# Gate blocks reordered around the attention transposes and value products of a hybrid decoder layer

## Chip, cores and metric

The kernel runs on one core of one Trainium2 chip. The metric is the device time of one execution in microseconds. Three runs of the kernel before gave 1137.96 us as the median (1137.63 to 1139.33).

## What is computed

One decoder layer in float32 on 256 tokens of width 1024. Cut to what matters:

```python
h = rms_norm(x, attn_norm_g)
z = h @ w_in                       # one projection, split into latents, queries, keys, gates
y_a = mla_branch(c_q, c_kv, k_pe)  # 8 heads, causal: q, k (64 + 32 rotary), v from low-rank latents
y_b = dsa_branch(q_b, k_b, v_b, q_idx, k_idx, w_idx)   # each query keeps its 64 best keys by an index score
merged = sigmoid(gate_a) * (y_a @ w_branch_mla) + sigmoid(gate_b) * (y_b @ w_branch_dsa)
x = x + merged @ w_out
x = x + moe_ffn(rms_norm(x))       # top 4 of 32 experts, clamped SwiGLU
return rms_norm(x, final_norm_g)
```

## The kernel before

Each engine runs its own program, written out in order by hand; semaphores join them. SyncE (SP) issues all weight loads from one queue, each behind a wait for its slot of on-chip memory to be free.

**Front.** The input is transposed and normalised into `hT`, then multiplied with units of `w_in` of 512 columns. The 2048 gate columns are computed apart from that, as 16 gate blocks: `gate_block` on PE is eight products in the source, which stand in the profile as 16 matmul records, of 128x128 weights by 256 columns into one of two banks (`ZB`), and ScalarE's `gate_evac` copies the bank to `sgT` (L1009). A gate block depends on little, so the source places gate blocks wherever PE is to be given work. PE and ScalarE follow the same written order of blocks, and block n waits for the copy of block n - 2.

**MLA up-projections.** For each of the two token tiles PE computes queries (two banks) and keys with values (two banks). ScalarE copies the queries out in two instructions (L1041, L1042) and the keys in two (L1046); `up_a` counts these, four for a tile, so `up_a` 6 means that the queries of both tiles are there and `up_a` 8 that the keys are there too. VectorE copies the values (L1306). GpSimd then rotates the rotary part of `q_ml` in place: four products (L1534 to L1537) and one sum (L1538), after `pool.wait_ge(up_a, 8)`. PE meanwhile runs two gate blocks, waits for the rotation (`ml_rot`) and transposes all heads of q and k: eight groups of four transposes (L535), which ScalarE (L1052) and VectorE (L1310) copy out in turn.

**Attention.** Twelve batches b = 0 to 11, four score blocks each: 0 to 5 are MLA, 6 to 11 the sparse branch. The body of the loop on PE is: the scores of the next batch (L573 or L585), the value products of the batch before (`values`, L718, for b up to 6; `pair_values`, L731, at b = 8 and 10), one gate block for b up to 10, and `turn_probs(b)`, four transposes of the probabilities (L535). On VectorE: `masked(b + 1)` scales, masks and finds the maximum (L1324 to L1332), `normalised(b)` divides by the sum (L1339, L1340) and releases `turn_probs(b)`, and then one part of the key selection (`next(parts)`). On ScalarE: the exponentials of batch b + 1 (L1059), at some batches the copy of finished outputs (`out_of`, L1069), the copy of the gate block, and the copy of the turned probabilities (L1080), which releases the value products of batch b. At b = 6 the value products are those of batch 5, at b = 8 those of batches 6 and 7, at b = 10 those of 8 and 9.

**Selection.** `topk()` is a generator of six parts, three for each token tile: three rounds of MAX8 and MATCH_REPLACE (L1267, L1269), three more, and the last two with the mask (L1274 to L1282). The first tile's three parts run ahead of the value copies; parts 4, 5 and 6 run in b = 0, 1 and 2. The mask of the second tile is first used at b = 8.

**Behind it.** Branch and output projections, routing, and then a loop over the experts, whose weights stream through twelve slots of 2 MB. The slots share their memory with the buffers of the front. The loads of the first expert units wait for steps of the front: for instance `load_gate_up(0, 1)` for `s_mx` 7 and for the value products of batch 5 (`pv_ps` 6).

Of the kernel before, what the change touches and what calls it, by code (L numbers as in the profile page):

```python
# [67 lines left out]

GATES_IDX = (2,)
GATES_ATT = (0, 1, 2, 3, 4, 5, 6, 7, 8, 9, 10)  # L70


CONST = {"ident": P, "ones": P, "slot": P, "before": P, "causal": P, "invfreq": ROPE // 2}
# [20 lines left out]
def build(nc, x, positions, attn_norm_g, w_in, mla_q_norm_g, mla_w_uq, mla_kv_norm_g, mla_w_ukv,  # L94
# [4 lines left out]
    with ctx:  # L99
# [3 lines left out]
        def sem(name):  # L103
            return ctx.enter_context(nc.semaphore(name))
# [155 lines left out]
        up_a = sem("up_a")  # L260
# [80 lines left out]
        def unit3(n, cols=BLK):  # L341
            return unit(n)[:, 0:KC * cols].rearrange("p (c n) -> p c n", c=KC)
# [9 lines left out]
        def landed_front(eng, n):  # L352

            eng.wait_ge(raw_in[n % RING], 16 * (n // RING + 1) + EXTRA[n % RING])
# [37 lines left out]
        def stepper(eng, signal):  # L392

            n = [0]

            def step(ins):
                n[0] += 1
                ins.then_inc(signal, 1)
                eng.wait_ge(signal, n[0])
            return step  # L400
# [127 lines left out]
        def _(pe):  # L528
            def gemm(o, lhs, rhs, n, start=True):
                for c in range(n):  # L530
                    mm = pe.matmul(o, lhs(c), rhs(c), start=start and c == 0, stop=c == n - 1)  # L531
                return mm

            def turned(o, src):
                return pe.transpose(o, src, ident)  # L535
# [33 lines left out]
            def scores(b):  # L569
                t, heads = BATCHES[b]  # L570
                w = P * (t + 1)
                for m, h in enumerate(heads):
                    mm = pe.matmul(SB[b % 2][:, m * w:(m + 1) * w], qmT[:, h, t * P:(t + 1) * P], kmT[:, h, 0:w],  # L573
                                   start=True, stop=True)
                mm.then_inc(s_ps, 1)
# [28 lines left out]
            def gate_block():  # L604

                nonlocal g_n
                n = U_G + g_n // 4
                if g_n % 4 == 0:
                    landed_front(pe, n)
                if g_n >= 2:  # L610
                    pe.wait_ge(g_ok, g_n - 1)
                else:
                    pe.wait_ge(z_ok, 7 + g_n)
                a = (g_n % 4) * P
                mm = gemm(ZB[g_n % 2][:, 0:TOKENS], lambda c: unit3(n)[:, c, a:a + P], lambda c: hT[:, c, :], KC)
                mm.then_inc(g_ps, 1)
                g_n += 1
# [55 lines left out]
                    mm = gemm(VB[j][:, :], lambda c: c_kvT[:, at], lambda c: up_kv[:, j * BLK:(j + 1) * BLK], 1)  # L673
                mm.then_inc(up_ps, 1)
            gate_block()
            gate_block()

            pe.wait_ge(ml_rot, 1)
            pe.wait_ge(c_ok, 2)
# [1 line left out]
            for j in range(4):  # L681
                for i, (src, out_ok) in enumerate(((q_ml, mq_ok), (k_ml, mk_ok))):
                    if j >= 2:
                        pe.wait_ge(out_ok, j - 1)
                    for h in (2 * j, 2 * j + 1):
                        for t in range(TT):
                            a = (h % 2) * TOKENS + t * P
                            tr = turned(TURN[(2 * j + i) % 4][0:QK, a:a + P], src[:, t, h, :])
                    tr.then_inc(mT_ps, 1)
            pe.wait_ge(mq_ok, 4)  # L690
            pe.wait_ge(mk_ok, 4)

            def scores_of(b):
                if b >= 2:
                    pe.wait_ge(s_mx, b - 1)
                if b < 6:
                    scores(b)
                else:
                    pe.wait_ge(s_mx, b)
                    pair_scores(b - 6, SB, s_ps)  # L700
# [40 lines left out]
            for b in range(12):  # L741
                if b < 6 or b in (7, 9):
                    scores_of(b + 1)
                if 0 < b < 7:
                    values(b - 1)
                elif b in (8, 10):
                    pair_values(b - 2)
                if b in GATES_ATT:
                    gate_block()
                turn_probs(b)  # L750

# [218 lines left out]
        def _(act):  # L970
# [35 lines left out]
            def gate_evac():  # L1006
                nonlocal g_n
                act.wait_ge(g_ps, g_n + 1)
                act.copy(sgT[:, g_n % KC, g_n // KC, :], ZB[g_n % 2][:, 0:TOKENS]).then_inc(g_ok, 1)  # L1009
                g_n += 1  # L1010
# [35 lines left out]
                    act.activation(k_ml[:, t, 4 * j:4 * j + 4, 0:NOPE], src[:, :, 0:NOPE], ACT.Copy,  # L1046
                                   scale=stat[:, 13 + t:14 + t]).then_inc(up_a, 1)
            gate_evac()
            gate_evac()
            for j in range(4):  # L1050
                act.wait_ge(mT_ps, 2 * j + 1)
                act.copy(qmT[:, 2 * j:2 * j + 2, :].rearrange("p h t -> p (h t)"), TURN[2 * j % 4][0:QK, :]).then_inc(mq_ok, 1)  # L1052

            def exps(b):
                t, heads = (BATCHES + PAIR_BATCHES)[b]
                w = P * (t + 1)
                act.wait_ge(s_mx, b + 1)
                for m in range(len(heads)):
                    ex = act.activation(prob[:, b % 2, m * w:(m + 1) * w], prob[:, b % 2, m * w:(m + 1) * w], ACT.Exp,  # L1059
                                        bias=mx[:, b % 2, m:m + 1], accum_out=den[:, b % 2, m:m + 1])  # L1060
                ex.then_inc(p_ex, 1)
# [10 lines left out]
            for b in range(12):  # L1072
                if b < 11:
                    exps(b + 1)
                if b:
                    out_of(b - 1)
                if b in GATES_ATT:
                    gate_evac()
                act.wait_ge(pT_ps, b + 1)
                act.copy(probT[:, b % 2, :], TB[b % 2][:, :]).then_inc(pT_ok, 1)  # L1080
# [88 lines left out]
        def _(dve):  # L1169
# [128 lines left out]
            parts = topk()  # L1298
            for _ in range(3):
                next(parts)  # L1300
            for t in range(TT):
                dve.wait_ge(up_ps, 2 * t + 2)
                dve.wait_ge(up_a, 4 * t + 4)
                for j in range(2):
                    src = VB[j][:, :].rearrange("p (h d) -> p h d", h=4)
                    dve.tensor_scalar(v_ml[:, t, 4 * j:4 * j + 4, :], src[:, :, NOPE:NOPE + V_DIM],  # L1306
                                      stat[:, 13 + t:14 + t], None, ALU.mult).then_inc(up_d, 1)
            for j in range(4):
                dve.wait_ge(mT_ps, 2 * j + 2)
                dve.tensor_copy(kmT[:, 2 * j:2 * j + 2, :].rearrange("p h t -> p (h t)"), TURN[(2 * j + 1) % 4][0:QK, :]).then_inc(mk_ok, 1)  # L1310
# [212 lines left out]
        @block.gpsimd  # L1523
        def _(pool):
            step = stepper(pool, pool_step)

            def rotate(view, heads, half, every):
                ta, tb = (x[:, :, 0:heads, 0:2 * half] for x in (ropc, ropd))
                shape = [P, TT, heads, half]
                cos = trig[:, 0, :, 0:16:every].unsqueeze(2).to_broadcast(shape)  # L1530
                sin = trig[:, 1, :, 0:16:every].unsqueeze(2).to_broadcast(shape)
                neg = nsin[:, :, 0:16:every].unsqueeze(2).to_broadcast(shape)
                x1, x2 = view[:, :, :, 0:half], view[:, :, :, half:2 * half]
                pool.tensor_tensor(ta[:, :, :, 0:half], x1, cos, ALU.mult)  # L1534
                pool.tensor_tensor(ta[:, :, :, half:2 * half], x2, cos, ALU.mult)
                pool.tensor_tensor(tb[:, :, :, 0:half], x2, neg, ALU.mult)
                step(pool.tensor_tensor(tb[:, :, :, half:2 * half], x1, sin, ALU.mult))  # L1537
                return pool.tensor_tensor(view, ta, tb, ALU.add)  # L1538


            pool.wait_ge(nsin_ok, 1)
            pool.wait_ge(z_ok, 6)
            step(rotate(z_qb[:, :, :].rearrange("p t (h d) -> p t h d", h=HEADS)[:, :, :, 0:ROT], HEADS, ROT // 2, 2))
            step(rotate(z_kv[:, :, 0:HD].unsqueeze(2)[:, :, :, 0:ROT], 1, ROT // 2, 2))
            pool.wait_ge(qi_ps, 3)
            for t in range(TT):
                last = pool.tensor_copy(kk[:, t, :, :], z_kv[:, t, 0:HD].unsqueeze(1).to_broadcast([P, 2, HD]))
            last.then_inc(qb_rot, 1)

            pool.wait_ge(z_ok, 8)  # L1550
            pool.wait_ge(c_sq, 1)
            pool.wait_ge(idx_ac, 6)
            step(rotate(z_ml[:, :, Q_LORA + KV_LORA:C_QB].unsqueeze(2), 1, ROPE // 2, 1))
            for t in range(TT):
                last = pool.tensor_copy(k_ml[:, t, :, NOPE:QK],
                                        z_ml[:, t, Q_LORA + KV_LORA:C_QB].unsqueeze(1).to_broadcast([P, HEADS, ROPE]))
            step(last)
            pool.wait_ge(up_a, 8)
            rotate(q_ml[:, :, :, NOPE:QK], HEADS, ROPE // 2, 1).then_inc(ml_rot, 1)


# [19 lines left out]
```

## Time and profile before

| | |
|---|---|
| median of three runs | 1137.96 us |
| the profiled execution | 1137.86 us |
| its span in the profile | 1136.1 us |
| PE busy | 1085.6 us (96%) |
| VectorE busy | 279.3 us (25%) |
| ScalarE busy | 163.5 us (14%) |
| GpSimd busy | 10.2 us (1%) |
| read from memory | 429.92 MB, 379 GB/s over the span |

The profiled execution's own time is 1.76 us over its span. Busy shares are means over stages that differ: attention lies between 96 and 162 us, the branch and output projections follow, and the expert loop runs from 232 us to the end. "PE L535" in a row is a group of PE's instructions at source line 535; a bracket at the end of a row gives the engine's idle time ahead of it and what ended it. The ends of matmuls are modelled and overlap the next start, so on PE the distance between two starts is the measure.

### The profile page before, as it was taken

The page shows a single profiled execution, that of the slowest core. Times are in us where ns is not written, and L with a number is a line of the kernel's source. Part 1 is how long each engine was busy: PE and PEld are TensorE (multiplying, and loading weights), DVE is VectorE, ACT ScalarE, POOL GpSimd, SP SyncE. Part 2 cuts the span into 40 slices and gives each one's busy share as a digit, 9 for nine tenths or more (in the row PEclk, how much of TensorE's full clock was granted, in tenths as well). Part 3 has the DMA queues.
Part 4 walks back from the last instruction along what each step waited for, and adds up shares of the span by engine and source line. Part 5 has one row for each costly group of instructions (what it writes and reads, how often), then busy time and mean ns, then how long its engine had stood idle before and what let it go on. Part 6 is the DMA issues. An engine that isn't in the chain of part 4 may idle for free.

```text
span 1136.1 us, 13139 instructions
## 1 busy us (share of the span) xinstructions
PE 1085.6 (96%) x5066; PEld 466.2 (41%) x5066; DVE 279.3 (25%) x663; ACT 163.5 (14%) x341; POOL 10.2 (1%) x28
## 2 busy tenths in 40 slices
PE   7999999999999999999999999999999999999996
PEld 5578777634333333333333333333333333333332
DVE  2056532322222222222222222222211111111123
ACT  2144440210000000101001010000000000000002
POOL 0101000000000000000000000000000000000000
PEclk9999999999999999999999999999999999999999
DMA  9813643878999999999999999999999999999994
GB/s 320 326 75 148 266 179 140 349 306 372 430 431 431 432 432 432 430 431 433 432 430 432 432 430 432 431 432 430 432 432 432 430 432 432 430 432 431 432 430 195
DMA packets 43410, 431.23 MB, mean 380 GB/s; under 512 B 5824, under 2 KB 8256, under 8 KB 18784
## 3 DMA queue, kind: packets, MB, share of 16 engines
q1 hardware_dynamic: 43392, 430.99, 90.2%
q8 instruction: 12, 0.20, 0.1%
q14 instruction: 6, 0.05, 0.0%
HBM read 429.92 MB, written 1.05 MB: 379 GB/s over the span
## 4 chain that ended last, share of the span: by engine, by line
PE 63%; DMA 22%; SPq 11%; DVE 2%; issue 1%; ACT 1%; another core or an unknown queue 0%; DVEq 0%; ACTq 0%
PE bank L894 24%; DMA raw<-in_w_gate_up 22%; PE bank L910 12%; PE bank L531 7%; SPq L441 7%; PE bank L535 5%; PE bank L564 4%; PE bank L833 3%; SPq L444 3%; PE bank L866 3%; PE bank L780 2%; PE bank L585 1%; PE bank L798 0%; DMA x_res<-in_x 0%; PE bank L876 0%
## 5 line engine op out<-in xcount | busy, mean ns | idle before, releaser
L894 PE MATMUL bank<-raw,xT 128*64 128x512 f32 x2048 | 462.0, 597 | 27.3 <-DMA raw<-in_w_gate_up 25.9
L894 PEld LDWEIGHTS bank<-raw,xT 128*64 128x64 f32 x2048 | 140.1, 137 | 321.0 <-issue 256.4
L910 PE MATMUL bank<-raw,actT 128*64 128x512 f32 x1024 | 232.3, 595 | 0.0
L1469 DVE COPY ev_gu<-bank 128x512 f32<-128x512 f32 x32 | 22.1, 691 | 497.9 <-PE bank L894 497.9
L910 PEld LDWEIGHTS bank<-raw,actT 128*64 128x64 f32 x1024 | 71.0, 137 | 131.7 <-issue 124.5
L1462 DVE TENSOR_TENSOR gub<-bank,bias_gu 128x512 f32<-128x512 f32 x64 | 43.9, 686 | 169.9 <-PE bank L535 169.9
L1129 ACT COPY ev_gu<-bank 128x512 f32<-128x512 f32 x32 | 18.7, 585 | 390.9 <-PE bank L894 390.9
L866 PE MATMUL bank<-ev,gated 64*128 64x512 f32 x256 | 63.6, 615 | 1.2 <-ACT ev L1139 0.8
L833 PE MATMUL bank<-x_res,onehot 128*64 128x512 f32 x264 | 62.3, 592 | 0.0
L531 PE MATMUL bank<-hT,front_raw 128*128 128x256 f32 x256 | 58.9, 383 | 0.0
L531 PEld LDWEIGHTS bank<-hT,front_raw 128*128 128x128 f32 x256 | 47.5, 190 | 9.5 <-issue 3.7
L564 PE MATMUL bank<-front_raw,hT 128*128 128x512 f32 (+2 forms) x128 | 46.4, 525 | 1.1 <-DVE hT L1201 1.1
L535 PEld LDWEIGHTS bank<-cst,ev_gu 128*128 128x128 f32 x256 | 33.9, 210 | 25.9 <-issue 25.9
L1134 ACT ACTIVATE ev_gu<-gub 128x512 f32<-128x512 f32 x32 | 20.2, 631 | 155.1 <-DVE gub L1471 155.1
L535 PE MATMUL bank<-cst,ev_gu 128*128 128x128 f32 x256 | 40.2, 301 | 0.0
L866 PEld LDWEIGHTS bank<-ev,gated 64*128 64x128 f32 x256 | 22.1, 186 | 41.7 <-issue 41.0
L833 PEld LDWEIGHTS bank<-x_res,onehot 128*64 128x64 f32 x264 | 19.0, 137 | 37.2 <-issue 37.0
L564 PEld LDWEIGHTS bank<-front_raw,hT 128*128 128x128 f32 x128 | 25.0, 201 | 20.5 <-issue 20.4
L1139 ACT COPY ev<-bank 128x512 f32<-128x512 f32 x32 | 18.8, 586 | 82.9 <-PE bank L910 82.9
L1113 ACT COPY ev<-bank 128x512 f32<-128x512 f32 x33 | 19.3, 585 | 66.6 <-PE bank L833 66.6
L1122 ACT COPY gated<-bank 128x256 f32<-128x256 f32 x32 | 11.9, 372 | 113.4 <-PE bank L535 113.4
L1485 DVE TENSOR_TENSOR actT<-gub,ev_gu 128x512 f32<-128x512 f32 x32 | 22.1, 691 | 24.3 <-PE bank L910 24.3
(235 smaller groups left out, 574.1 us busy)
## 6 DMA issues: line engine op xcount, KB each, us to landing
raw<-in_w_gate_up SPq DMA_DIRECT2D x128, 2048.0 KB, 43.0
raw<-in_w_down SPq DMA_DIRECT2D x64, 2048.0 KB, 45.8
front_raw<-in_w_in SPq DMA_DIRECT2D x6, 2048.0 KB, 13.6
front_raw<-in_w_out SPq DMA_DIRECT2D x2, 2048.0 KB, 9.6
front_raw<-in_w_branch_mla SPq DMA_DIRECT2D x1, 2048.0 KB, 7.7
front_raw<-in_w_branch_dsa SPq DMA_DIRECT2D x1, 2048.0 KB, 7.7
front_raw<-in_w_in SPq DMA_DIRECT2D x1, 1664.0 KB, 16.3
x_res<-in_x SPq DMA_DIRECT2D x2, 512.0 KB, 4.5
```

The lines of the kernel that those rows point to most:

```text
L441: sp.dma_start(raw[:, slot, :], w_gu_v[e, u // 2, :, u % 2 * UNIT:(u % 2 + 1) * UNIT]).then_inc(raw_in[slot], 16)
L444: sp.dma_start(raw[:, slot, :], w_dn_v[e, u]).then_inc(raw_in[slot], 16)
L531: mm = pe.matmul(o, lhs(c), rhs(c), start=start and c == 0, stop=c == n - 1)
L535: return pe.transpose(o, src, ident)
L564: mm = pe.matmul(ZB[t][:, 0:w], hT[:, c, t * P:(t + 1) * P], unit3(n, w)[:, c, :], start=c == 0, stop=c == KC - 1)
L780: mm = pe.matmul(B[2 * t + n][:, :], mT[:, c, t * P:(t + 1) * P], unit3(U_WO + n)[:, c, :], start=c == 0, stop=c == KC - 1)
L833: mm = pe.matmul(PREP[half * SLOTS:(half + 1) * SLOTS, :], onehot[:, t, :], xs[:, t, half * BLK:(half + 1) * BLK], start=t == 0, stop=t == ...
L866: mm = pe.matmul(ACC[2 * t + half][:, :], scat[rows, t * P:(t + 1) * P], ev[rows, :], start=False, stop=True, skip_group_check=True)
L894: mm = pe.matmul(GU[pair][half * SLOTS:(half + 1) * SLOTS, :], xT[:, c, b, :], w[:, at:at + BLK], start=u == 0 and k == 0, stop=last and k ...
L910: mm = pe.matmul(DN[half * SLOTS:(half + 1) * SLOTS, :], actT[:, c, u, :], w[:, at:at + BLK], start=u == 0 and c == 0, stop=u == DN_UNITS ...
L1462: dve.tensor_tensor(gub[:, pair, :].rearrange("p (j s) -> p j s", s=SLOTS), GU[pair][:, :].rearrange("p (j s) -> p j s", s=SLOTS), bias_gu ...
L1469: dve.tensor_copy(ev_gu[:, 1, :], GU[1][:, :]).then_inc(lin_ev, 1)
```

## The change

Four edits. (1) Of the two gate blocks between the up-projections and the q and k transposes, the second goes behind the transposes on PE, and its copy behind the q copies on ScalarE. (2) At b = 6, 8 and 10 the gate block goes ahead of the value products, with its copy ahead of `out_of` on ScalarE. (3) One more selection part runs ahead of the k copies on VectorE, so b = 0 runs part 5, b = 1 part 6, and b = 2 none. (4) GpSimd's rotation of `q_ml` waits for `up_a` 6 in place of 8. The number of gate blocks stays 16.

```diff
+GATES_FIRST = (6, 8, 10)
...
             gate_block()
-            gate_block()
...
                     tr.then_inc(mT_ps, 1)
+            gate_block()
             pe.wait_ge(mq_ok, 4)
...
                     scores_of(b + 1)
+                if b in GATES_FIRST:
+                    gate_block()
                 if 0 < b < 7:
                     values(b - 1)
                 elif b in (8, 10):
                     pair_values(b - 2)
-                if b in GATES_ATT:
+                if b in GATES_ATT and b not in GATES_FIRST:
                     gate_block()
                 turn_probs(b)
...
             gate_evac()
-            gate_evac()
...
                 act.copy(qmT[:, 2 * j:2 * j + 2, :].rearrange("p h t -> p (h t)"), TURN[2 * j % 4][0:QK, :]).then_inc(mq_ok, 1)
+
+            gate_evac()
...
                     exps(b + 1)
+                if b in GATES_FIRST:
+                    gate_evac()
                 if b:
                     out_of(b - 1)
-                if b in GATES_ATT:
+                if b in GATES_ATT and b not in GATES_FIRST:
                     gate_evac()
...
+            next(parts)
             for j in range(4):
                 dve.wait_ge(mT_ps, 2 * j + 2)
...
-            pool.wait_ge(up_a, 8)
+            pool.wait_ge(up_a, 6)
             rotate(q_ml[:, :, :, NOPE:QK], HEADS, ROPE // 2, 1).then_inc(ml_rot, 1)
```

## Rows read from the trace of the kernel before

**Rows 1.** Windows: stretch, its us, engines' busy us (count), PEclk, DMA share, GB/s.
```profile
120.00:188.00 68.00, 65.98 (x354) 54.30 (x353) 24.86 (x52) 23.23 (x60) 0.00 (x0) 1.00 0.38 152
...
250.50:254.00 3.50, 3.40 (x14) 2.44 (x12) 1.19 (x3) 0.59 (x1) 0.00 (x0) 0.57 1.00 426
254.00:264.00 10.00, 8.68 (x42) 3.58 (x44) 3.48 (x7) 0.04 (x1) 0.00 (x0) 0.98 0.67 259
...
260.00:1115.00 855.00, 827.79 (x3878) 294.43 (x3874) 178.75 (x370) 85.16 (x154) 0.00 (x0) 1.00 1.01 431
```

**Rows 2.** Chain that ended last, in order of time: start us, us, what.
```profile
251.13 2.78 PE bank L535 x12
...
274.43 1.65 PE bank L535 x12
...
1049.82 49.49 DMA raw<-in_w_gate_up
```

**Rows 3.** Timeline of PE, 84 to 98 us: start us, us, instructions.
```profile
84.81 7.07 PE L531 MATMUL bank<-hT,front_raw 128*128 128x256 f32 x32
91.72 0.60 PE L535 MATMUL bank<-cst,q_ml 128*96 128x128 f32 x4
...
94.77 0.60 PE L535 MATMUL bank<-cst,area_p 128*96 128x128 f32 x4
96.20 2.02 PE L573 MATMUL bank<-area_k,x1T 96*128 96x128 f32 x16 [0.83 <-ACT x1T L1052]
```

**Rows 4.** Timeline of VectorE, ScalarE and PE, 101 to 120 us.
```profile
101.52 0.42 DVE L1267 MAX8 top<-score 128x8 f32<-128x256 f32 x1
...
104.47 0.42 DVE L1327 TENSOR_SCALAR area_p<-bank 128x256 f32<-128x256 f32 x1
...
109.24 3.72 PE L531 MATMUL bank<-hT,front_raw 128*128 128x256 f32 x16
...
111.53 0.51 ACT L1059 ACTIVATE area_p<-area_p,mx 128x256 f32<-128x256 f32 x1 [3.05 <-DVE mx L1332]
111.59 0.69 DVE L1340 TENSOR_TENSOR area_p<-area_p,den 128x512 f32<-128x512 f32 x1
...
112.20 0.42 DVE L1267 MAX8 top<-work 128x8 f32<-128x256 f32 x1
...
112.80 0.60 PE L535 MATMUL bank<-cst,area_p 128*128 128x128 f32 x4
...
113.44 0.58 ACT L1080 COPY area_p<-bank 128x512 f32<-128x512 f32 x1
...
114.19 0.66 PE L718 MATMUL bank<-area_p,v_ml 128*64 128x128 f32 x8
...
114.78 3.72 PE L531 MATMUL bank<-hT,front_raw 128*128 128x256 f32 x16
...
116.84 0.42 DVE L1327 TENSOR_SCALAR area_p<-bank 128x256 f32<-128x256 f32 x1
...
119.36 0.65 PE L535 MATMUL bank<-cst,area_p 128*128 128x128 f32 x4 [0.86 <-DVE area_p L1340]
```

**Rows 5.** Timeline of PE, 130 to 133 us.
```profile
130.73 0.60 PE L535 MATMUL bank<-cst,area_p 128*128 128x128 f32 x4
132.00 0.66 PE L718 MATMUL bank<-area_p,v_ml 128*64 128x128 f32 x8 [0.67 <-ACT area_p L1080]
```

**Rows 6.** Timeline of ScalarE, GpSimd and VectorE, 83 to 93 us.
```profile
83.88 0.47 ACT L1042 ACTIVATE q_ml<-bank,stat 128x256 f32<-128x256 f32 x1
...
85.01 0.84 ACT L1046 ACTIVATE area_p<-bank,stat 128x256 f32<-128x256 f32 x2 [0.67 <-PE bank L531]
...
85.99 0.73 POOL L1534 TENSOR_TENSOR ropc<-q_ml,trig 128x256 f32<-128x256 f32 x1 [11.84 <-ACT area_p L1046]
...
88.86 1.26 POOL L1538 TENSOR_TENSOR q_ml<-ropc,ropd 128x512 f32<-128x512 f32 x1
...
92.79 0.69 DVE L1310 COPY area_k<-bank 96x512 f32<-96x512 f32 x1 [5.96 <-PE bank L535]
```

## Prediction, written before the result

> **What bounds the kernel now.** I read the windows first. From 260 to 1115 us the DMA share is 1.01 at 431 GB/s; between 120 and 188 us it is 0.38 [rows 1]. So three quarters of the kernel is one unbroken weight stream, and the chain of waits ends on it: its last DMA step is a load of 49.49 us [rows 2]. Nothing in this change touches that stretch. What the change can move is when the stream starts. In 254 to 264 us the DMA share is still 0.67 [rows 1]: slots are missing there, and slots are freed by PE finishing its steps. PE is busy 65.98 of 68.00 us in 120 to 188, so ahead of the stream PE's order sets the clock, and a microsecond taken from PE's path before 188 us should come off the end one for one. The question is how much PE really waits in the edited stretch. The PE timeline shows four kinds of wait: 0.83 us ahead of the first scores [rows 3], 0.86 us at 119.36 for VectorE [rows 4], and 0.67 us three times, at b = 6, 8 and 10, for ScalarE's copy [rows 5]. All I can win by filling is of that size, 3.7 us by the idle times, plus what starts earlier.
>
> **Edit 4 and edit 1, up to the first scores.** The second pair of query copies ends at 83.88 + 0.47 = 84.35; GpSimd started at 85.99 because it waited for the keys too [rows 6]. ScalarE's copy of the keys ended at 85.01 + 0.84 = 85.85, 0.14 us ahead of that, so with `up_a` 6 I put the start at 84.35 + 0.14 = 84.49. The rotation took 85.99 to 88.86 + 1.26 = 90.12, 4.13 us, so it now ends at 88.62. On PE two gate blocks filled 84.81 to 91.72, 3.46 us each, and hid the rotation wholly [rows 3]. With one of them PE is free at 88.27 and the transposes start at 88.70 (0.08 for the signal, an estimate from neighbouring starts): 3.02 us earlier. Now add the moved block. The eight transpose groups are 3.05 / 7 = 0.44 us apart, so they take 3.49; the gate block then takes 3.56 when a different product follows (109.24 to 112.80, [rows 4]). The scores start at 88.70 + 3.49 + 0.02 + 3.56 = 95.77 against 96.20: 0.43 us earlier. The moved block hides the copies that cost 0.83 us, and it hides its own copy too: ScalarE has nothing to do there until the first maxima. If the cover were gone the 0.83 would return.
>
> **Edit 3, ahead of the loop.** VectorE was idle for 5.96 us up to 92.79, that is from 86.83 [rows 6]. Part 4 takes 101.52 to 104.47 = 2.95 us [rows 4], so it ends at 89.78, when the first group of k transposes is just ready (88.70 + 1.07 = 89.77, by 91.72 to 92.79). It costs nothing in front.
>
> **Edit 3, in the loop.** This is where I expect the edit to disappoint. The stall at 119.36 is the only one of b = 0 to 4: the gate block from 114.78 would be over at 118.34, so start to start it costs 1.02 us [rows 4]. Removing 2.95 us of VectorE's work looks like more than enough. But the parts slide: b = 0 now runs part 5 (as long as part 4) and b = 1 runs part 6, which takes 112.20 to 116.84 = 4.64 us and formerly lay in b = 2 [rows 4]. So batch 2's probabilities come later by 4.64 - 2.95 = 1.69 us and earlier by 0.43: the product that ended at 111.59 + 0.69 = 112.28 ends at 113.54, and the transposes of batch 2 start at 113.59. PE would be there at 112.80 - 0.43 = 112.37. A new stall of 1.22 us takes the place of the old one. And a second small one follows: ScalarE's exponentials, formerly at 111.53, start at 112.79, and ScalarE was back to back from there to its copy at 113.44; the copy now starts at 114.70 and ends at 115.28. The value products, which started at 114.19, start at 115.34, 1.15 later. From there PE needs 0.59 + 3.56 to the next transposes: 119.49 against 119.36. VectorE has no selection left and is ready by then (masking batch 4 and normalising batch 3 took from 116.84 to just ahead of 119.36, 2.5 us; from the scores, out about 1.5 us behind 113.59, they end near 117.6). So behind b = 3 the kernel stands 0.13 us later than before, and edits 1, 3 and 4 together give nothing. Bounds: with no second stall and no new first one it would be 0.43 + 1.02 = 1.45 us earlier; with the second stall doubled, 0.5 us later. I take 0.13 later because each start in it is a row plus a shift.
>
> **Edit 2.** At b = 6 the transposes of batch 5 start at 130.73 and take 0.44; the value products start at 132.00 [rows 5]. That is 0.83 us of hole, of which the profile counts 0.67 as idle. The gate block fits: its bank was copied a block ago, and the copy of the probabilities (0.58 us, as in [rows 4]) is done long before the block of 3.56 us is over. The same holds at b = 8 and b = 10, three in all. For each I take 0.80 us, between the counted 0.67 and the full 0.83: 2.4 us. Bounds 2.0 and 2.5. Queued behind: on ScalarE the output copy at b = 6 and 8 now sits ahead of the copy of the turned probabilities and may delay it by 0.1 us, which nobody needs for two batches. On SP, the load of the second expert unit waits for the value products of batch 5, which end some 3 us later; the queue is 0.62 idle in this stretch [rows 1] and the unit is used at 232 us, so nothing.
>
> **Sum.** -0.13 + 2.4 = 2.3 us earlier at 160 us, carried to the end by PE's order and the stream. The profiled execution took 1137.86 us (span 1136.1 plus 1.76), so 1135.6 us. It lies 0.1 us from the median of the runs, so I leave it.
>
> **Rivals.** *A, the selection part pays.* For it: the row at 119.36 names VectorE, and VectorE is nearly without a gap from 97 us. If part 6 in b = 1 makes no stall, the gain is 0.43 + 1.02 + 2.4 = 3.85 us: 1134.0. Against it: part 6 is 1.69 us longer than the part it replaces and PE had only 0.5 us of room there.
>
> *B, the rotation is held by the selection.* Edits 3 and 4 put VectorE's part 4 (86.83 to 89.78) beside GpSimd's rotation (84.49 to 88.62); before, VectorE was idle for most of it. If VectorE keeps GpSimd out of memory while the part runs, the last two operations of the rotation (a quarter of 4.13 - 1.26, 0.72 us, and 1.26 us [rows 6]) start at 89.78, it ends at 91.76, and the transposes, the scores and all behind them come 3.1 us later than in my sum: 0.8 us later than before, 1138.7. The kernel is slower from a rotation that ends 2.3 us late. No row of this trace has the two side by side, so the cost lies between 0 and 3.1; I take 0, since the first product ran 0.73 us [rows 6] while VectorE was copying values and the rotation as a whole kept a steady pace. On this the Trainium skill, "SBUF — State Buffer", section "Who interferes with whom", says that a VectorE instruction with at most one SBUF input, outside the two-port modes, does not contend with GpSimd, while one with two inputs or in such a mode can block it fully. By that rule MAX8 and MATCH_REPLACE leave the rotation alone and the sum stands; by the lock it would be B.
>
> *C, the clock.* In 250.5 to 254 us the granted clock is 0.57 on the mean [rows 1], so most of that stretch ran at the lower level, and twelve transposes take 2.78 us where the next item's take 1.65 [rows 2]: 1.1 us on the path just ahead of the stream. If the shifted program is spared it, 1134.5; if the new stall of 1.22 us at 113 us brings such a stretch of its own, 1136.7. Against: PE stood still 0.86 us at 119 [rows 4], and the windows behind it show a clock of 1.00 [rows 1].
>
> **Chances.** Forecast 0.60 (own range 1135.0 to 1136.4, from the bounds of edit 2 and the second stall), A 0.13, B 0.09, C 0.18, equally to both sides. The range runs from 1133.8, just past A, to 1137.9; only B and stray runs lie outside. A measurement can tell some 0.2% (2.3 us) from nothing, and my forecast sits on that line. Faster by more: half the forecast, A, half of C, 0.50. Within: 0.46. Slower: 0.04, as even B stays within 0.2%.
>
> **What would show it.** Right: transposes of q at about 88.7, first scores at 95.8; PE waiting 1.0 to 1.3 us for VectorE's L1340 ahead of batch 2's transposes near 113.6 and some 0.3 us for ScalarE's L1080 behind them; no wait at batch 3; no idle time at L718 and L731 for b = 6, 8 and 10, and their batches 0.8 us shorter. Wrong: POOL operations longer or apart (B), no stall at batch 2 (A), another length of the 0.57 stretch (C), or a DMA share under 1 behind 262 us.

## The result, and the profile after

The changed kernel took 1137.15 us (median of 19 runs, 1132.94 to 1138.42); the kernel before took 1138.84 us beside it (19 runs, 1135.55 to 1141.23). The ratio of the two is 0.9979, 95% interval 0.9969 to 0.9988: 2.4 us faster (0.0021 of 1138.84, interval 1.4 to 3.5 us), where 2.3 us were forecast; the two medians lie only 1.7 us apart. The predicted 1135.6 us is 1.5 us under the new median, because the kernel before came out 0.9 us higher over 19 runs than over the first three, and because the medians moved 0.6 us less than forecast; times scatter (last section). The new median is inside the full range of the prediction and 0.75 us outside the forecast's own 1135.0 to 1136.4.

The profiled executions differ by only 1.0 us in span (1136.1 and 1135.1). Why they understate the change is seen as soon as a common place is taken as zero. ScalarE's second copy of the second tile's queries starts at 83.88 us before [rows 6] and at 85.63 us after, although nothing ahead of it was changed: by the chain of waits PE's second unit of the input projection ends at 34.40 us in this execution and at 32.64 in the one of before, so the 1.75 us were lost by then. From that copy to the first MLA branch product it is 75.13 us before (83.88 to 159.01) and 72.48 us after (85.63 to 158.11). So 2.65 us went away inside the stretch, and this "stretch" is the measure of all experiments below.

PE's timeline of the changed kernel (start us, us, instructions, and in brackets the idle time ahead and what ended it), which answers to [rows 3 to 5]:

```profile
90.44 0.64 PE L536 MATMUL bank<-cst,q_ml 128*96 128x128 f32 x4 [0.26 <-POOL q_ml L1545]
...
93.97 3.62 PE L532 MATMUL bank<-hT,front_raw 128*128 128x256 f32 x16
97.43 1.95 PE L574 MATMUL bank<-area_k,x1T 96*128 96x128 f32 x16
...
108.85 1.03 PE L574 MATMUL bank<-area_k,x1T 96*128 96x256 f32 x4
109.81 0.66 PE L719 MATMUL bank<-area_p,v_ml 128*64 128x128 f32 x8
110.40 3.72 PE L532 MATMUL bank<-hT,front_raw 128*128 128x256 f32 x16
115.18 0.66 PE L536 MATMUL bank<-cst,area_p 128*128 128x128 f32 x4 [1.07 <-DVE area_p L1347]
115.67 1.03 PE L574 MATMUL bank<-area_k,x1T 96*128 96x256 f32 x4
116.74 0.66 PE L719 MATMUL bank<-area_p,v_ml 128*64 128x128 f32 x8
117.33 3.72 PE L532 MATMUL bank<-hT,front_raw 128*128 128x256 f32 x16
120.88 0.60 PE L536 MATMUL bank<-cst,area_p 128*128 128x128 f32 x4
...
132.19 0.60 PE L536 MATMUL bank<-cst,area_p 128*128 128x128 f32 x4
132.63 3.62 PE L532 MATMUL bank<-hT,front_raw 128*128 128x256 f32 x16
136.18 0.66 PE L719 MATMUL bank<-area_p,v_ml 128*64 128x128 f32 x8
136.76 0.66 PE L536 MATMUL bank<-cst,area_p 128*128 128x128 f32 x4
...
158.11 1.89 PE L532 MATMUL bank<-mlaT,front_raw 128*128 128x256 f32 x8
```

Only two waits are left in the whole stretch: 0.26 us for the rotation and 1.07 us for VectorE, now at batch 2 (115.18) and no longer at batch 3 (120.88 has no bracket). At b = 6 the gate block (132.63) follows the transposes at once and the value products (136.18) have no wait. Less 1.75 us these starts are 88.69 for the first transposes (88.70 was forecast), 95.68 for the first scores (95.77), 113.43 for the transposes of batch 2 (113.59) and 119.13 for those of batch 3 (119.49).

The stream behind it is what it was. Windows of the changed kernel (columns as in [rows 1]), and two rows of its chain of waits, which answer to [rows 2]:

```profile
85.00:158.00 73.00, 71.64 (x417) 57.79 (x415) 41.24 (x101) 32.72 (x100) 4.06 (x5) 1.00 0.48 184
250.00:252.00 2.00, 2.00 (x10) 1.83 (x10) 0.66 (x1) 0.00 (x0) 0.00 (x0) 0.55 1.02 434
252.00:254.00 2.00, 1.01 (x5) 0.61 (x3) 1.41 (x4) 0.63 (x1) 0.00 (x0) 0.59 1.01 434
260.00:1115.00 855.00, 827.42 (x3876) 294.58 (x3874) 178.80 (x370) 85.54 (x155) 0.00 (x0) 1.00 1.01 431
```
```profile
250.24 2.78 PE bank L536 x12
...
1048.89 49.48 DMA raw<-in_w_gate_up
```

The DMA share is 1.01 at 431 GB/s as before, and the slow stretch of 250 to 254 us is there again (granted clock 0.55 and 0.59; twelve transposes take 2.78 us). PE is 0.90 us ahead of the trace of before at the branch products (158.11 against 159.01), 0.89 ahead at the slow transposes (250.24 against 251.13), and the last load of the chain is 0.93 ahead (1048.89 against 1049.82). The shift arrives whole.

### The profile page after: what moved, and what is told of

Read it like the earlier page. It is cut to its first block, busy times and chain, and to the rows that moved or that the text cites. A ratio compares the mean times of both kernels' runs of the same rounds, so it can differ in the third digit from the quotient of the medians.

```text
span 1135.1 us, 13140 instructions
## 1 busy us (share of the span) xinstructions
PE 1087.4 (96%) x5066; PEld 467.8 (41%) x5066; DVE 279.4 (25%) x663; ACT 163.9 (14%) x341; POOL 10.2 (1%) x28
## 4 chain that ended last, share of the span: by engine, by line
PE 63%; DMA 22%; SPq 11%; DVE 2%; issue 1%; ACT 1%; POOL 0%; another core or an unknown queue 0%; POOLq 0%; DVEq 0%; ACTq 0%
PE bank L897 24%; DMA raw<-in_w_gate_up 22%; PE bank L913 12%; SPq L442 7%; PE bank L532 7%; PE bank L536 5%; PE bank L565 4%; PE bank L836 3%; SPq L445 3%; PE bank L869 3%; PE bank L783 2%; PE bank L586 1%; PE bank L801 0%; DMA x_res<-in_x 0%; PE bank L879 0%
```

## Experiments

Four of these kernels (the value products' gate blocks alone, the changed kernel without them, the selection part alone, the rotation that waits for the keys) ran only once each. Of them only the traces are used, and not the times.

**The value products' gate blocks alone.** Edits 1, 3 and 4 are undone:

```diff
+            gate_block()
             gate_block()
...
                     tr.then_inc(mT_ps, 1)
-            gate_block()
...
-            next(parts)
             for j in range(4):
...
-            pool.wait_ge(up_a, 6)
+            pool.wait_ge(up_a, 8)
```

> Only the gate blocks at b = 6, 8 and 10 go ahead of the value products; the rest is as before. Measure: the stretch from ScalarE's second-tile copy of the queries (L1042 of the kernel before) to the first MLA branch product, 75.13 us before and 72.48 us in the changed kernel. Theory (three holes of 0.8 us on PE, independent of the other edits): 75.13 - 2.4 = 72.7, with the stall of 0.86 us at batch 3 still there. Rival (the holes only close because the selection part was moved and VectorE is ahead): 75.1.

The stretch was 72.76 us: 2.37 us of the change's 2.65 come from this edit alone, 0.79 us a place. PE's waits ahead of the first scores and at batch 3 were both still there, and no others:

```profile
95.79 2.02 PE L574 MATMUL bank<-area_k,x1T 96*128 96x128 f32 x16 [0.82 <-ACT x1T L1055]
...
118.95 0.66 PE L536 MATMUL bank<-cst,area_p 128*128 128x128 f32 x4 [0.86 <-DVE area_p L1345]
```

The rival falls: the holes close with the selection left where it was.

**The changed kernel without it.**

```diff
-GATES_FIRST = (6, 8, 10)
+GATES_FIRST = ()
```

> The changed kernel with its gate blocks at b = 6, 8 and 10 back behind the value products. Theory: waits of 0.67 us for ScalarE's copy are back three times, stretch 72.48 + 2.4 = 74.9, so the other three edits together are worth only 0.2 to 0.3 us. Rival (the moved selection part carries the gain): 73.5 or less.

The stretch was 74.85 us, 2.37 us above the changed kernel, the same amount from the other side. The three waits are back. PE's timeline of this kernel:

```profile
114.87 0.66 PE L536 MATMUL bank<-cst,area_p 128*128 128x128 f32 x4 [1.06 <-DVE area_p L1347]
133.16 0.66 PE L719 MATMUL bank<-area_p,v_ml 128*64 128x128 f32 x8 [0.67 <-ACT area_p L1086]
143.73 1.08 PE L732 MATMUL bank<-area_p,sq 128*64 128x512 f32 x4 [0.68 <-ACT area_p L1086]
154.72 1.08 PE L732 MATMUL bank<-area_p,sq 128*64 128x256 f32 x8 [0.67 <-ACT area_p L1086]
```

The brackets count 0.67 us each, 2.0 in all, but 2.37 us are lost: the start-to-start hole is larger than the idle time, since the modelled end of a matmul overlaps the next start. The other three edits together are worth 75.13 - 74.85 = 0.28 us.

**The selection part alone**, in the kernel before:

```diff
+            next(parts)
             for j in range(4):
                 dve.wait_ge(mT_ps, 2 * j + 2)
```

> The kernel before with only the selection part moved ahead of the k copies. Theory (the longest part slides into b = 1, where PE has half a microsecond of room): the stall at batch 3 goes, one of about 1.2 us comes at batch 2 and a small one behind it; stretch 75.13 + 0.3 = 75.4, no gain. Rival A (less VectorE work in the loop pays): the stall of 0.86 us goes and none comes, 74.1.

The stretch was 75.44 us, 0.31 us longer than before, although VectorE has 2.95 us less to do inside the loop. The wait at batch 3 was gone and one of 1.07 us stood at batch 2:

```profile
115.59 0.66 PE L536 MATMUL bank<-cst,area_p 128*128 128x128 f32 x4 [1.07 <-DVE area_p L1346]
```

This decides against rival A.

**The changed kernel without the selection part.**

```diff
-            next(parts)
             for j in range(4):
```

> The changed kernel without the extra selection part ahead of the k copies (parts 4, 5, 6 in b = 0, 1, 2 as before). Theory: PE waits 0.86 us at batch 3 again but not at batch 2, stretch 72.48 - 0.3 = 72.2, time 0.3 us below the changed kernel, not measurable. Rival A (the selection part pays): stretch 73.5 or more, a microsecond slower than the changed kernel.

The stretch was 72.14 us, 0.34 us shorter than in the changed kernel, with the wait of 0.85 us back at batch 3 and none at batch 2. This kernel is 2.99 us under the one of before (75.13), 2.37 of them from edit 2, so edits 1 and 4 together are worth 0.62 us, and edit 3 takes 0.34 of that away again. Median 1136.54 us (12 runs) beside 1136.99 us for the changed kernel, ratios to before 0.9972 and 0.9973: the times can't tell them apart, as expected, and the traces can.

**Part 6 left where it was.** If the stall comes from the long part sliding into b = 1, it is enough to leave b = 1 empty:

```diff
                 normalised(b)
-                next(parts, None)
+                if b != 1:
+                    next(parts, None)
```

> The changed kernel, with part 6 of the selection left at b = 2 (b = 1 runs none). Theory: neither stall exists, PE is never late for VectorE in b = 0 to 5: stretch 72.48 - 1.3 = 71.2, time 1.3 us below the changed kernel and 3.7 us below the kernel before. Rival (the stall at batch 2 hides another wait, such as ScalarE's copies): stretch 72 or more.

PE's timeline of this kernel:

```profile
89.53 0.64 PE L536 MATMUL bank<-cst,q_ml 128*96 128x128 f32 x4 [0.27 <-POOL q_ml L1546]
...
107.50 0.60 PE L536 MATMUL bank<-cst,area_p 128*128 128x128 f32 x4
...
113.04 0.60 PE L536 MATMUL bank<-cst,area_p 128*128 128x128 f32 x4
...
118.58 0.63 PE L536 MATMUL bank<-cst,area_p 128*128 128x128 f32 x4
```

Behind 89.53 no row up to the branch products has a bracket, and the transposes of batches 1, 2 and 3 are 5.54 us apart, which is PE's own work. The stretch was 71.12 us: 1.36 us less than the changed kernel and 4.01 us less than before. The rival, another wait behind the stall (72 us or more), falls. The median was 1134.61 us (6 runs) against 1140.22 us for before in the same session, ratio 0.9958, interval 0.9942 to 0.9973. It beats both kernels in the medians; against the changed kernel (0.9973, interval 0.9960 to 0.9985) the intervals of the times overlap, and it is the trace that shows the 1.36 us.

**The rotation waits for the keys again.**

```diff
-            pool.wait_ge(up_a, 6)
+            pool.wait_ge(up_a, 8)
```

> The changed kernel with the rotation waiting for up_a 8 again. Theory: the rotation starts about 1.5 us later, PE waits for it 1.8 us instead of 0.4, first scores and everything behind them 1.4 us later: stretch 73.9. The rotation then lies wholly beside VectorE's selection part; its operations stay at 0.73 and 1.26 us if the two do not hold each other. Rival B (VectorE holds GpSimd): operations longer or apart, stretch 75 or more.

The stretch was 73.96 us, 1.48 us above the changed kernel, and PE waited 1.76 us for the rotation in place of 0.26. The earlier start is worth its whole length, since the one gate block that edit 1 leaves there no longer covers the rotation. Edit 1 and edit 4 alone, each in the kernel before, were not run. Operations two to four now lie beside VectorE's selection part (88.61 to 91.51), and the fifth for most of its length. Timelines of this kernel, GpSimd and then VectorE:

```profile
87.85 0.73 POOL L1541 TENSOR_TENSOR ropc<-q_ml,trig 128x256 f32<-128x256 f32 x1 [11.85 <-ACT area_p L1049]
88.54 0.73 POOL L1542 TENSOR_TENSOR ropc<-q_ml,trig 128x256 f32<-128x256 f32 x1
89.23 0.73 POOL L1543 TENSOR_TENSOR ropd<-q_ml,nsin 128x256 f32<-128x256 f32 x1
89.92 0.73 POOL L1544 TENSOR_TENSOR ropd<-q_ml,trig 128x256 f32<-128x256 f32 x1
90.73 1.26 POOL L1545 TENSOR_TENSOR q_ml<-ropc,ropd 128x512 f32<-128x512 f32 x1
...
88.61 0.41 DVE L1273 MAX8 top<-score 128x8 f32<-128x256 f32 x1
89.06 0.09 DVE L1275 MATCH_VALUE_LOAD work<-top,score 128x8 f32 x1
89.13 0.41 DVE L1275 MATCH_REPLACE8 work<-top,score 128x256 f32<-128x256 f32 x1
...
91.10 0.41 DVE L1275 MATCH_REPLACE8 work<-top,work 128x256 f32<-128x256 f32 x1
```

0.73 and 1.26 us, 0.69 us apart, are the durations of [rows 6], where VectorE was idle for most of it. MAX8 and MATCH_REPLACE keep their 0.41 to 0.43 us too. Rival B falls. The Trainium skill, "SBUF — State Buffer", section "Who interferes with whom", has it that a VectorE instruction with at most one SBUF input, outside the two-port modes, does not contend with GpSimd; the two timelines agree with that.

**More work on PE ahead of the stream.** The result of the added products is not used:

```diff
+            stay_warm(18)
             project(0, 0)
```

> The changed kernel with 18 idle matmuls of 0.116 us (2.1 us) on PE ahead of the output projection, their result unused. Theory (PE's order ahead of the weight stream is carried to the end one for one): 2.1 us above the changed kernel, both in the span behind this place and in the time. Rival (the stream is bound by memory alone and takes up shifts ahead of it): 0 to 1 us.

The dose was twice what I meant: each of the 18 products is two matmuls in the records, so 4.2 us were added and not 2.1:

```profile
186.01 4.18 PE L801 MATMUL bank<-cst 128*128 128x128 f32 x36
```

From the first branch product to the first expert product it was 76.85 us against 72.84 in the changed kernel, 4.01 us more. From there to the end of the span it was 903.08 us, against 904.15 in the changed kernel's trace and 902.92 in its second one, whose clock around the first expert's turn was 1.00 as in this run (it was 0.90 in the first; last section). The median rose from 1136.99 to 1142.29 us, 5.3 us, with a scatter of 5.8 us between runs. In the traces the stream gave nothing back, so the rival falls; that the median rose by a microsecond more than was added I can't separate from the scatter.

**The changed kernel a second time**, as the measure of that session:

> The changed kernel unaltered, as the measure for the runs beside it. 2.0 to 2.8 us below the kernel before; stretch from ScalarE's second-tile query copy to the first MLA branch product 72.5 us.

The stretch was 72.46 us, 0.02 us from the first trace; 1136.99 us, ratio 0.9973. Unlike whole times, the stretch repeats in these two traces to a few hundredths.

## Why the prediction came out as it did

- **PE's order ahead of the stream decides, and the end follows one for one.** Right: 0.90 us at the branch products was 0.93 us at the last load, and the added 4.0 us came through.
- **Edits 1 and 4, 0.43 us to the first scores.** The scores came 11.80 us behind the query copy against 12.32: 0.52 us. The transposes were right to 0.01 us; the moved block took 3.46 us, the value of [rows 3], and not 3.56. (The prediction speaks of four kinds of wait and lists three; its 3.7 us are the sum of the three.)
- **Edit 3 trades one stall for another.** Right in mechanism: the stall is at batch 2 (1.07 us in the bracket, 1.23 us start to start, 1.22 forecast), and the selection part alone costs 0.31 us.
- **The second stall and the term of +0.13 us.** This is the step that was mis-sized. The value products of batch 2 were to start 1.75 us behind the transposes and started 1.56 us behind (115.18 to 116.74), where 1.39 is the distance without a wait (112.80 to 114.19 before). So of the 0.36 us forecast as a second stall 0.17 came, and the expected sign, a wait of some 0.3 us for ScalarE's copy, is not there: no row shows one. I had read ScalarE as back to back over the 1.91 us from its exponentials to its copy [rows 4]; in the changed kernel that took 1.72 us. The difference lies between the last two starts, the gate block's copy and the copy of the probabilities: 0.44 us before, 0.26 after (rows below). The row ahead, from the output copy to the gate block's copy, took 0.47 and 0.46. In the kernel before the copy of the probabilities had waited for PE's transposes, behind whose start it came by 0.64 us (112.80 to 113.44); with PE late it comes by 0.91 us (115.18 to 116.09), straight behind the gate block's copy. The rest of the 0.41 us between the forecast's 0.13 us of loss and the measured 0.28 us of gain are the 0.09 us ahead of the first scores and two steps of 0.07 and 0.06 us: a group on PE that starts behind a wait takes that much longer to the next start (first scores 1.86 us before, 1.79 after; transposes of batch 3 0.50 us before, 0.44 after). The kernel before, on the same stretch of ScalarE:

```profile
113.00 0.37 ACT L1009 COPY sgT<-bank 128x256 f32<-128x256 f32 x1
```

ScalarE's timeline of the changed kernel:

```profile
114.37 0.51 ACT L1063 ACTIVATE area_p<-area_p,mx 128x256 f32<-128x256 f32 x1 [4.73 <-DVE mx L1339]
...
115.37 0.56 ACT L1073 COPY mlaT<-bank 128x512 f32<-128x512 f32 x1
115.83 0.37 ACT L1012 COPY sgT<-bank 128x256 f32<-128x256 f32 x1
116.09 0.59 ACT L1086 COPY area_p<-bank 128x512 f32<-128x512 f32 x1
```

- **Edit 2, three times 0.80 us.** 0.79 us each. Right, and right to take the distance of starts above the counted idle time.
- **Rival C, the clock.** The half that put a slow stretch behind the new stall falls: from 85 to 158 us the clock is 1.00. The other half, that the change spares the slow stretch at 250 us, falls too: it stood in the first trace of the changed kernel and not in the second. That the clock moves whole microseconds is true, but from run to run of one program.
- **The sum.** 2.3 us forecast, 2.65 us in the traces, 2.4 us in the times. That 2.3 and 2.4 lie so close is in part luck: the interval of the times spans some 2 us, and the traces show the forecast 0.4 us short, all of it in the term of +0.13 us.

## What to carry to other kernels

Here PE, which works nearly all the time, gained only from its own waits: count them start to start, and ask of each block that is moved whether it fills one. Moving work out of a loop did not help, because it shifted the pieces behind it, so that the longest landed where there was least room: check each iteration's slack against its own piece. Against the kernel with the selection left alone (72.14 us), moving the part lost 0.34 us, and moving it with one iteration left empty gained 1.02 us. For changes of a few tenths of a percent compare a stretch between two instructions of one trace, which repeated to 0.02 us in two traces, and not whole times, which scattered over 5.5 us.

## What the runs showed of the hardware

A part of the scatter goes with TensorE's clock. In a trace a stretch at the lower of its two levels appears or not, with the same program. Windows over the same times of four traces: the kernel before, the changed kernel's first trace, its second one, and the value gate blocks alone:

```profile
0.00:16.00 16.00, 8.92 (x36) 8.04 (x37) 6.15 (x25) 5.46 (x9) 0.20 (x4) 0.89 0.94 288
215.00:235.00 20.00, 18.44 (x132) 13.79 (x132) 9.09 (x47) 5.00 (x10) 0.00 (x0) 1.00 0.56 216
245.00:262.00 17.00, 15.57 (x64) 7.23 (x62) 5.36 (x10) 3.06 (x4) 0.00 (x0) 0.90 0.81 328
```
```profile
0.00:16.00 16.00, 9.11 (x32) 8.08 (x33) 5.78 (x23) 5.46 (x9) 0.20 (x4) 1.00 0.92 285
215.00:235.00 20.00, 18.44 (x134) 13.70 (x134) 9.09 (x47) 5.00 (x10) 0.00 (x0) 1.00 0.56 211
245.00:262.00 17.00, 15.57 (x64) 7.30 (x62) 5.30 (x10) 2.50 (x3) 0.00 (x0) 0.90 0.82 333
```
```profile
215.00:235.00 20.00, 18.44 (x126) 14.65 (x127) 9.08 (x47) 5.00 (x10) 0.00 (x0) 0.91 0.55 211
245.00:262.00 17.00, 15.48 (x70) 6.78 (x68) 5.27 (x10) 3.08 (x4) 0.00 (x0) 1.00 0.88 361
```
```profile
215.00:235.00 20.00, 18.44 (x119) 13.67 (x120) 8.40 (x46) 4.34 (x10) 0.00 (x0) 0.91 0.50 200
245.00:262.00 17.00, 15.57 (x58) 6.52 (x56) 5.05 (x10) 2.50 (x3) 0.00 (x0) 0.80 0.74 301
```

The column ahead of the last two is the granted clock; means of 0.91, 0.90 and 0.80 hold a stretch at the lower level. Between 215 and 235 us, the routing stage, PE has many short waits. Where the clock fell there (0.91, in two of the ten traces), the way from the first branch product to the first expert product took 74.46 us; in the seven others without added work it took 72.82 to 72.84 us. One such stretch costs 1.62 us. Between 245 and 262 us, around the first expert's turn, the mean was 1.00 in three traces, 0.90 in three and 0.80 in four, and the way from the first expert product to the end of the span took 902.9 to 903.1, 903.9 to 904.3 and 905.3 to 905.5 us. None of the edits touches these places.

The first stage scatters too: the query copy started anywhere from 83.47 to 86.04 us in the ten traces. The granted clock does not explain this. In the two traces where it was 0.89 on the mean of the first 16 us (the kernel before and the value gate blocks alone) the copy came earliest, at 83.88 and 83.47 us; in the eight with 1.00 it came at 84.70 us or later.

Together the three parts are of the size of the spread of the times, 1132.94 to 1138.42 us for one kernel. What makes one execution lose the clock and another not, and what moves the first stage, stays open; no run here was made to tell it.
